# Attention rows scaled inside the turn: a product of the unscaled probabilities with a diagonal of reciprocal sums

**Profile.** The page is one execution under the profiler, slowest core; times in us unless marked ns, Lnnn a source line. Parts: engine busy times, 40 slices in busy tenths (PEclk is TensorE's granted clock), DMA queues, the critical chain, the costliest instruction groups (busy, mean ns, idle before and its releaser), DMA issues.

```text
span 2143.8 us, 43196 instructions
## 1 busy us (share of the span) xinstructions
PE 2085.6 (97%) x16686; PEld 2022.6 (94%) x16686; DVE 1580.9 (74%) x2530; ACT 1032.8 (48%) x1958; POOL 306.7 (14%) x473
## 2 busy tenths in 40 slices
PE   8999999998899999999999999999999999999999
PEld 6999997676899989999999999998999999999999
DVE  6766654555433598888888888899888888888876
ACT  5433324555322455555555555565545555554554
POOL 2410002444111141111112111110000000000000
PEclk9999999999999999999999999999999999999999
DMA  5333235882323235464646454586554545454563
GB/s 166 87 91 89 78 104 187 263 252 75 91 86 88 70 100 160 128 168 121 168 118 172 123 164 132 155 251 180 143 145 139 149 138 146 138 146 138 166 169 105
DMA packets 436567, 299.58 MB, mean 140 GB/s; under 512 B 17586, under 2 KB 407444, under 8 KB 436420
## 3 DMA queue, kind: packets, MB, share of 16 engines
q1 hardware_dynamic: 423332, 265.42, 44.1%
q0 software_dynamic: 13088, 32.26, 4.5%
HBM read 259.16 MB, written 38.47 MB: 139 GB/s over the span
## 4 chain that ended last, share of the span: by engine, by line
PE 82%; DVE 7%; DMA 4%; ACT 3%; issue 3%; SPq 2%; POOL 0%; ACTq 0%; DVEq 0%
PE ps L2374 10%; PE ps L2377 10%; PE ps L2376 10%; PE ps L2436 8%; PE ps L2438 8%; PE ps L2437 8%; PE ps L2044 7%; PE ps L2045 7%; PE ps L2048 7%; DMA d_raw<-u_rows 3%; DVE w_lo L1870 1%; PE ps L2220 1%; PE ps L2244 1%; DVE s_sum L1894 1%; PE ps L2291 1%
## 5 line engine op out<-in xcount | busy, mean ns | idle before, releaser
L2436 PE MATMUL ps<-d_fac,w_hi 128*128 128x272 f32 x1792 | 523.5, 292 | 10.7 <-DVE w_lo L1870 6.0
L2438 PE MATMUL ps<-d_fac,w_lo 128*128 128x272 f32 x1792 | 518.1, 289 | 0.0
L2437 PE MATMUL ps<-d_fac,w_hi 128*128 128x272 f32 x1792 | 516.4, 288 | 0.0
L2044 PE MATMUL ps<-act_lo,w_hi 128*128 128x272 f32 x1280 | 352.6, 293 | 8.5 <-DVE w_lo L1344 6.5
L2436 PEld LDWEIGHTS ps<-d_fac,w_hi 128*128 128x128 f32 x1792 | 337.1, 188 | 16.7 <-issue 13.1
L2045 PE MATMUL ps<-act_hi,w_hi 128*128 128x272 f32 x1280 | 347.5, 290 | 0.0
L2437 PEld LDWEIGHTS ps<-d_fac,w_hi 128*128 128x128 f32 x1792 | 337.6, 188 | 0.0
L2438 PEld LDWEIGHTS ps<-d_fac,w_lo 128*128 128x128 f32 x1792 | 337.0, 188 | 0.0
L2048 PE MATMUL ps<-act_hi,w_lo 128*128 128x272 f32 x1280 | 266.9, 290 | 0.0
L2044 PEld LDWEIGHTS ps<-act_lo,w_hi 128*128 128x128 f32 x1280 | 243.0, 190 | 12.3 <-issue 8.7
L2045 PEld LDWEIGHTS ps<-act_hi,w_hi 128*128 128x128 f32 x1280 | 242.8, 190 | 0.0
(11 more groups left out here) (281 smaller groups left out, 4417.8 us busy)
## 6 DMA issues: line engine op xcount, KB each, us to landing
w_raw<-in_w_up SPq DMA_DIRECT2D x128, 512.0 KB, 6.2
w_raw<-in_w_down SPq DMA_DIRECT2D x100, 512.0 KB, 4.9
w_raw<-in_w_qkv SPq DMA_DIRECT2D x48, 512.0 KB, 3.8
u_rows<-t_buf POOLq DMA_DIRECT2D x128, 136.0 KB, 2.1
d_raw<-u_rows SPq DMA_DIRECT2D x31, 544.0 KB, 3.9
w_raw<-in_w_o SPq DMA_DIRECT2D x32, 512.0 KB, 4.0
v_page<-in_cache_v SPq DMA_DIRECT2D x64, 256.0 KB, 5.2
d_raw<-u_rows SPq DMA_DIRECT2D x31, 408.0 KB, 5.5
```

What stands on the lines that cost most here:

```text
L2044: pe.matmul(out[:, a, :], wh, l[:, cols], start=start, stop=False)
L2436: pe.matmul(out, wh[:, c % 4], lo, start=start and c == 0, stop=False, skip_group_check=not start)
L2437: pe.matmul(out, wh[:, c % 4], hi, start=False, stop=False, skip_group_check=not start)
L2438: ins = pe.matmul(out, wl[:, c % 4], hi, start=False, stop=c == UC - 1, skip_group_check=not start)
```

**Old kernel.**

| What | Value |
|---|---|
| Median of three runs | 2146.1 us |
| Profiled execution, its own time | 2145.39 us |
| Its span, first to last instruction | 2143.8 us |
| Mean granted clock of TensorE | 0.995 of full speed |
| PE busy over the span | 2085.6 us, 97% |
| DVE, ACT, POOL busy | 74%, 48%, 14% |
| Attention stage, 340 to 552 us | 212 us, PE busy 189.0 us in it |

**Reference program.**

```
s = einsum('btkgd,bskd->bkgts', qi, k) * HEAD_DIM ** -0.5
logits = s + (cqi[..., :, None] - ck[..., None, :])          # cumulative log forget gates
p = softmax(where(causal, logits, -inf), axis=-1)
out = einsum('bkgts,bskd->btkgd', p, v)
```

**Modification.** POOL no longer passes over the probabilities. For each unit it writes a 128 x 128 diagonal matrix instead, the identity with each row scaled by that row's `rinv`, into one of three buffers `inv_diag`. PE turns the unscaled probabilities by an ordinary product with that diagonal as its moving operand, in place of a transpose with the identity: since out = probs^T x diag(rinv), column q of the result is row q of the probabilities times its reciprocal sum. The number and shape of the blocks stay (128 x 128, t + 1 for each unit, 160 in all), and so do the places of all calls in each engine's order. POOL's instruction gets one more wait, for `p_turned` of the unit three before, which read the same diagonal buffer. The new buffer lies behind `c_diag` in memory that was free in this stage.

```diff
+        inv_diag, _, o = at("inv_diag", [P, 3, P], F32, o)
         assert o <= act_end
...
                 n, t, w = unit_of(u)
                 pool.wait_ge(rinv_made, u + 1)
-                nc.gpsimd.tensor_scalar(probs_of(u)[:, 0:w], probs_of(u)[:, 0:w], rinv[:, u % NPS:u % NPS + 1],
+                if u >= 3:
+                    pool.wait_ge(p_turned, u - 2)
+                nc.gpsimd.tensor_scalar(inv_diag[:, u % 3], ident[:], rinv[:, u % NPS:u % NPS + 1],
                                         None, ALU.mult).then_inc(normed, 1)
...
                 for j in range(t + 1):
-                    ins = pe.transpose(ps[:, PT_BANK, j * P:(j + 1) * P], probs_of(u)[:, j * P:(j + 1) * P], ident[:])
+                    ins = pe.matmul(ps[:, PT_BANK, j * P:(j + 1) * P], probs_of(u)[:, j * P:(j + 1) * P],
+                                    inv_diag[:, u % 3], start=True, stop=True)
                 ins.then_inc(p_turned, 1)
```

**Estimate beforehand.** PE was taken to bound the attention from 376.7 to 523 us. The profiled 2145.39 us plus 9.7 us on PE gave 2155.1 us, the median's counterpart 2155.8; forecast 2155.5 us, 8-in-10 range 2148 to 2164 us.

**Outcome.** New time over old: 1.0049, so close to no change.

The changed kernel takes 2157.33 us (median of 5 runs, 2153.82 to 2160.76) against 2146.1 us (5 runs, 2141.57 to 2148.35). The ratio is 1.0049 with a 95% interval of 1.0035 to 1.0063, so the change costs 7.5 to 13.5 us. The forecast of 2155.5 us, slower, holds. The profiled execution took 2154.8 us, 9.4 us more than that of before; its span is 2153.1 us.

What follows compares the result with a forecast made beforehand.

Steps and rivals of the forecast that it cites:

- The bound: Attention, 376.7 to 523 us: PE is the fullest engine, busy 133.16 of 146.3 us, and the chain runs mostly on it.
- The price of a block: PE's turn: a float32 product takes two instructions, 0.226 us against 0.11, so about 0.115 us more for each block.
- The rule of the Trainium skill: Rival on PE's turn: a block costs four times as much, 26 us over 80 chain blocks, 2171 us; chance 0.04.
- What is on the chain: Turns on the chain that ended last: 73 from 376.7 to 523 us, 8.4 us; 7 after 544.4 us, 0.8 us.
- exposed ones: Of 46 off-chain turns between 376.7 and 523 us, 5.3 us added, 0.5 us was booked as not covered by idle time.
- the last stretch: 544.4 to 552 us, PE busy throughout: 7 turns on the chain cost 0.8 us.
- What is hidden: Turns before 376.7 us (21, 2.4 us) and from 523 to 544.4 us (13, 1.5 us): covered, booked at nothing.
- The pass: POOL's scaling of the probabilities: its removal relieves POOL of 31 us, off the chain, worth 0 to 0.3 us gained.
- The new wait: POOL's wait for the turn of three units before: over 1.7 us before POOL could start, so costs nothing.
- All exposed: Rival: all 160 added passes on PE count, also where booked as hidden: 18.4 us, or 2164 us; chance 0.15.
- all hidden: Rival: PE's idle time takes all added passes and waits for POOL go: 2145 to 2146 us, not slower; chance 0.13.
- The clock gave nothing back: Rival: fuller PE slots avert the clock's fall near 369 us, worth about 1 us; faster through clock or POOL 0.04.

Runs made afterwards that it cites:

- the product alone: Kernel before with the turn as an ordinary product with the identity, POOL still scaling the rows in place: 2156.36 us, ratio 1.0040.
- POOL's part alone: Changed kernel with the turn a transpose with the identity again; POOL writes diagonals that nobody reads: 2146.94 us, ratio 1.0001.
- The experiment with the product in these places alone: Kernel before with the product with the identity only in units 0 to 9 and 57 to 60, 33 of 160 blocks: 2147.43 us, ratio 1.0002.
- moving that copy: Kernel before with ACT's copy of the turned block ahead of the unit's exponentials, or only of the sample sequence's long one: 2146.26 and 2147.41 us.
- two of the variants: Changed kernel with fp32r product, 2149.34 us; kernel before with ACT's copy ahead of the unit's exponentials in units 3 to 55, 2146.26 us.

**Why the prediction was right.**

*The bound.* PE, in the stretch from 376.7 to 523 us. Confirmed: the product alone gives the loss, POOL's part alone gives nothing.

*The price of a block.* 0.115 us was forecast from the earlier trace rows and 0.115 us is what the trace shows. The rule of the Trainium skill ("TensorE: Matmul & The Clock Gate", Terms), by which the transpose mode is four times faster for FP32, does not fit this shape: 0.226 against 0.11 us. The advice of the Trainium skill ("Perfetto Trace Analysis", Transposes), to turn with a transpose, agrees with the trace for float32. With fp32r the product takes the same 0.11 us as the transpose.

*What is on the chain.* Forecast between 376.7 and 523 us were 8.4 us for 73 turns and 0.5 us for exposed ones, 8.9 us; it was 7.2 us (turn of unit 10 to turn of unit 56). The term was 1.7 us too large. Of 119 x 0.115 = 13.7 us added, 7.2 show in time and 4.3 came out of PE's idle time; the other 2.2 us are not accounted for by these rows. The product alone gives the same 7.2 us between these turns, so the miss is no scatter. The forecast let the chain keep its course, and it did not: 85 blocks are on it afterwards and not 73, and its detours over DVE and ACT are shorter. Which turns were covered after all stays open. In the last stretch 0.8 us was forecast and 0.6 came.

*What is hidden.* Nothing was booked ahead of 376.7 us, and the turn of unit 10 starts 0.37 us earlier than before. Nothing was booked for 523 to 544 us, and 0.6 us came. There the clock was 0.84 in place of 0.92, and the chain ran over a turn of three blocks at 539.66 us, which took 1.28 us at the lower clock; with the product alone, where no turn of this stretch is on the chain, it was 0.3 us (530.59 to 550.65 us). The experiment with the product in these places alone shows both covers. The sum was 9.7 us; the stage lengthened by 8.4 us, and by 9.6 us with the product alone (219.6 - 210.0), and the ratio says 7.5 to 13.5 us. That the profiled executions differ by 9.4 us, so close to 9.7, is in part luck: 8.4 us are the stage and 1.2 us scatter behind it.

*POOL.* The pass was booked at nothing; the diagonals alone give a ratio of 1.0001. I said that PE would not wait for POOL. That failed in one place, at 379.55 us, for 1.40 us. POOL in order of time, changed kernel:

```profile
376.38 1.27 POOL L805 TENSOR_TENSOR c_diag<-c_row,causal 128x512 f32<-128x512 f32 x1 [8.05 <-DMA c_row<-c_rows]
377.64 1.91 POOL L815 TENSOR_SCALAR inv_diag<-ident,rinv 128x128 f32<-128x128 f32 x3
```

Three diagonals were queued behind `diagonal`, which waited 8.05 us for the forget row's transfer. I had checked the queue behind the new wait, but not what the new instruction itself is queued behind. It cost nothing, since before the change the turn of that unit waited for ACT's copy until 379.92 us.

*The new wait.* Forecast as over before POOL could start. It did hold POOL 3 times, 7.0 us in all. Two buffers made that 111.8 us, without a loss.

*The rivals.* All exposed (18.4 us) fell with the interval and with the hidden places; all hidden fell with the interval. The clock gave nothing back that can be seen: its fall near 369 us is gone (1.00 up to 376.3 us in the changed kernel), and the turn of unit 10, behind the transfer, starts only 0.37 us earlier, about as much as its first `scores`.

**What to carry to other kernels.**

Before work is moved from an idle engine to the fullest one, count what a block costs there in instructions: here a float32 product was two where the transpose was one, and 31 us of POOL work were given up for 8 to 10 us of the end. The chain of waits gave the size, 9.7 us for 8.4, by its share of the 160 blocks, though it did not keep its course; the idle time beside it covers the rest only until it is used up. And a wait put down to one copy may belong to the whole order of its engine: here moving that copy mostly moved the wait.

**What the runs showed of the hardware.**

With fp32r operands the block of 128 x 128 takes 0.11 us from start to start, as the float32 transpose does, and 0.226 us in float32 in two instructions. The granted clock fell in different places from one kernel to the next, with the same work around it: in the last stretch of the stage it was 1.00 before and after the change and 0.84 in two of the variants, where the stage was 2.4 and 2.9 us longer. Two kernels that were still within 0.2 us of the one before at the turn of unit 46 (the diagonals alone) and of unit 54 (the fp32r product) were 1.4 us behind it a few us later, where the clock was 0.57 from 493 to 497 us and 0.66 from 515 to 520 us. So a stage's difference of 1 to 3 us can be the clock's and not the change's.
